# The first modulation by blocks of columns, with the K and Q units stepping by channel tile

## The diff under test

The 2048 columns are loaded in four blocks of 512 instead (the shift and the scale of two channel tiles each), from rows of 256 columns, with the first K and Q weights between them. The eight x tiles are transposed first. For each block TensorE multiplies all eight row tiles, ScalarE copies, TensorE transposes, VectorE adds the bias and makes shift and scale of two channel tiles, which are then split. The K unit takes two channel tiles, then the next block's columns are multiplied, and the Q unit takes the same two channel tiles, the next block's transpose standing between its two steps. So Q is projected before the phase end, no longer behind it. The sample tokens' part of `h` is made with the rest of the channel tile instead of once for all, and the copies of `h` in full precision move to rooms that held x.

```diff
@@ -299,12 +300,12 @@
             last.then_inc(unit_done, 1)
 
 
-        ada_ring = [cut(2048 * i, 2048) for i in range(6)]
-        h_f32 = [cut(T * i, T) for i in range(3)]
+        ada_ring = [cut(4096 * i, KD, 2, 256) for i in range(3)]
+        h_f32 = [mix[:, i, :] for i in range(4)]
         xs_tile = cut(12288, 1024, rows=TS)
         vec_rows, c_rows = cut(13312, P, rows=NV), cut(13312 + P, P, rows=NC * KD)
         junk = cut(13568, 1024)
-        mod_rows = cut(14592, 512)
+        first_cols = cut(14592, P)
         ff_w = cut(15104, KD, FH)
         c_pad = cut(15168, KD, 32)
         squares = cut(15424, 1024)
...
@@ -591,8 +592,12 @@
                 sp.dma_start(xall[:, t, :], xp_v[:, t, :]).then_inc(x_landed[t // 2], 16)
             sp.sem_inc(raw_landed[0], 16)
 
-            def load_ada(k):
-                sp.dma_start(ada_ring[k % 6], ada_v[:, k, 0:2048]).then_inc(ada_landed[k % 6], 16)
+            def load_ada(c):
+                for i in range(2):
+                    for row in range(2):
+                        at = KD * P * row + 256 * c
+                        sp.dma_start(ada_ring[c % 3][:, 4 * i:4 * i + 4, row, :], ada_v[:, 4 * i:4 * i + 4, at:at + 256])\
+                            .then_inc(ada_landed[2 * (c % 3) + i], 16)
 
             def load(n, slot, src, width=P):
                 if not (isinstance(n, int) and n < 2):
@@ -602,14 +607,16 @@
                 sp.dma_start(w_raw[:, slot, :].rearrange("p (k n) -> p k n", n=width), src)\
                     .then_inc(raw_landed[slot], 16)
 
-            for k in range(KD):
-                if k >= 6:
-                    sp.wait_ge(ada_used, k - 5)
-                load_ada(k)
+            load_ada(0)
             load(U_FOX, U_FOX % 2, w_in_v[:, :, O_FK:O_FK + P])
+            load_ada(1)
+            load(U_FOX + 1, (U_FOX + 1) % 2, w_in_v[:, :, O_FQ:O_FQ + P])
+            load_ada(2)
+            sp.wait_ge(ada_used, 2)
+            load_ada(3)
             for g in range(G):
                 for j, off in enumerate((O_FK, O_FQ, O_FV)):
-                    if g or j:
+                    if g or j == 2:
                         n, slot, _ = number(U_FOX, 0, 0, 3 * g + j)
                         load(n, slot, w_in_v[:, :, off + P * g:off + P * g + P])
             def load_heads(first, last):
...
@@ -822,9 +829,6 @@
                 pool.wait_ge(x_norm, step)
                 nc.gpsimd.tensor_tensor(stat[:, first:last], stat[:, first:last], half[:, first:last], ALU.pow)\
                     .then_inc(x_norm, 1)
-            pool.wait_ge(hs_step, 3)
-            nc.gpsimd.tensor_sub(h_lo[:, :, L:T], junk[:, 0:KD * TS].rearrange("p (d t) -> p d t", t=TS),
-                                 h_hi[:, :, L:T].bitcast(F32)).then_inc(hs_step, 1)
             phase_end(pool, "pool", 1)
 
 
...
@@ -1078,19 +1083,22 @@
                 act.wait_ge(h_tr, t + 1)
                 ACTIVATE(x_cols[:, :, P * t:P * t + P], psum[:, 1024 + 1024 * (t % 2):2048 + 1024 * (t % 2)]
                          .rearrange("p (k c) -> p k c", c=P), ACT.Copy).then_inc(h_copied, 1)
-            act.wait_ge(ada_used, KD)
-            ACTIVATE(mod_rows, bank(0), ACT.Copy).then_inc(mod_step, 1)
-            act.dma_start(ff_w, w_in_v[:, :, O_FF:O_FF + FH]).then_inc(vecs_landed, 16)
-            split_hi(act, 1, 1, 16, slot_free=True)
-            act.wait_ge(mod_step, 3)
-            for d in range(KD):
-                ACTIVATE(h_hi[:, d, 0:L], x_cols[:, d, 0:L], ACT.Identity, scale=pre1[:, d, 0:1],
-                         bias=mod[:, d, 0:1]).then_inc(h_raw, 1)
-                if d == 0:
-                    act.wait_ge(hs_step, 2)
-                    ACTIVATE(h_hi[:, :, L:T], junk[:, 0:KD * TS].rearrange("p (d t) -> p d t", t=TS), ACT.Copy)\
-                        .then_inc(hs_step, 1)
-            split_hi(act, 2, 0, 32, slot_free=True)
+                if t == 1:
+                    split_hi(act, 1, 1, 16, slot_free=True)
+            act.wait_ge(first_tr, 1)
+            ACTIVATE(x_cols[:, :, L:T], bank(1).rearrange("p (k c) -> p k c", c=TS), ACT.Copy).then_inc(h_copied, 1)
+            for c in range(KD // 2):
+                act.wait_ge(ada_used, 2 * c + 2)
+                ACTIVATE(first_cols, bank(6, 0, P), ACT.Copy).then_inc(first_copied, 1)
+                act.wait_ge(first_mod, 2 * c + 1)
+                for d in (2 * c, 2 * c + 1):
+                    ACTIVATE(h_hi[:, d, 0:L], x_cols[:, d, 0:L], ACT.Identity, scale=pre1[:, d, 0:1],
+                             bias=mod[:, d, 0:1]).then_inc(h_raw, 1)
+                    if d % 2 == 0:
+                        act.wait_ge(first_mod, 2 * c + 2)
+                        ACTIVATE(h_hi[:, d:d + 2, L:T], mix[:, d % 4:d % 4 + 2, L:T], ACT.Copy).then_inc(first_copied, 1)
+                if c == 0:
+                    split_hi(act, 2, 0, 32, slot_free=True)
             ACTIVATE(lb[:, :], lb_diff[:, :], ACT.Sigmoid)
             ACTIVATE(omlb[:, :], lb_diff[:, :], ACT.Sigmoid, scale=-1.0)
...
@@ -1509,37 +1511,42 @@
                 v.scalar_tensor_tensor(dst[:, :, :], mod[:, row * KD:row * KD + KD, :], 1.0 if plus_one else 0.0, w,
                                        ALU.add, ALU.mult)
 
-            times_norm(pre1, 1, V_N1, True)
-            dve.drain().then_inc(mod_step, 1)
-
-            hs_tmp = junk[:, 0:KD * TS].rearrange("p (d b l) -> p d b l", b=NB, l=LS)
-            dve.wait_ge(hs_step, 1)
-            v.tensor_tensor(hs_tmp, bank(1).rearrange("p (d b l) -> p d b l", b=NB, l=LS),
-                            pre1[:, :, 1:NC].unsqueeze(3).broadcast_to([P, KD, NB, LS]), ALU.mult)
-            dve.drain()
-            v.tensor_tensor(hs_tmp, hs_tmp, mod[:, 0:KD, 1:NC].unsqueeze(3).broadcast_to([P, KD, NB, LS]), ALU.add)
-            dve.drain().then_inc(hs_step, 1)
-            flat = junk[:, 0:KD * TS].rearrange("p (d t) -> p d t", t=TS)
-
-            def h_tile(d):
-
-                if d >= 3:
-                    dve.wait_ge(ff_used, d - 2)
-                v.tensor_scalar(h_f32[d % 3][:, 0:L], x_cols[:, d, 0:L], pre1[:, d, 0:1], mod[:, d, 0:1], ALU.mult,
-                                ALU.add)
-                v.tensor_copy(h_f32[d % 3][:, L:T], flat[:, d, :])
-
-            h_tile(0)
             split_lo(dve, 1, 1)
-            for d in range(KD):
-                if 0 < d and d + 1 < KD:
-                    h_tile(d + 1)
+            dve.wait_ge(h_copied, NT + 1)
+            mod_1 = mod[:, 0:NM1, :].rearrange("p (r m) i -> p r m i", m=KD)
+            bias_1 = vec[:, V_AB:V_AB + NM1].rearrange("p (r m) -> p r m", m=KD)
+            for c in range(KD // 2):
+                two = slice(2 * c, 2 * c + 2)
+                homes = slice(2 * c % 4, 2 * c % 4 + 2)
+                dve.wait_ge(first_tr, c + 2)
+                v.tensor_tensor(mod_1[:, :, two, :],
+                                bank(6, P, 2 * P).rearrange("p (r m x) -> p r m x", m=2, x=32)[:, :, :, 0:NC],
+                                bias_1[:, :, two].unsqueeze(3).broadcast_to([P, 2, 2, NC]), ALU.add)
                 dve.drain()
-                dve.wait_ge(h_raw, d + 1)
-                v.tensor_sub(h_lo[:, d, 0:L], h_f32[d % 3][:, 0:L], h_hi[:, d, 0:L].bitcast(F32)).then_inc(h_split, 1)
-                if d == 0:
-                    h_tile(1)
-            split_lo(dve, 2, 0)
+                v.scalar_tensor_tensor(pre1[:, two, :], mod[:, KD + 2 * c:KD + 2 * c + 2, :], 1.0,
+                                       vec[:, V_N1 + 2 * c:V_N1 + 2 * c + 2].unsqueeze(2).broadcast_to([P, 2, NC]),
+                                       ALU.add, ALU.mult)
+                dve.drain().then_inc(first_mod, 1)
+                if c >= 2:
+                    dve.wait_ge(ff_used, 2 * c - 2)
+                new = mix[:, homes, L:T].rearrange("p d (b l) -> p d b l", l=LS)
+                v.tensor_tensor(new, x_cols[:, two, L:T].rearrange("p d (b l) -> p d b l", l=LS),
+                                pre1[:, two, 1:NC].unsqueeze(3).broadcast_to([P, 2, NB, LS]), ALU.mult)
+                v.tensor_scalar(h_f32[2 * c % 4][:, 0:L], x_cols[:, 2 * c, 0:L], pre1[:, 2 * c, 0:1],
+                                mod[:, 2 * c, 0:1], ALU.mult, ALU.add)
+                dve.drain()
+                v.tensor_tensor(new, new, mod[:, two, 1:NC].unsqueeze(3).broadcast_to([P, 2, NB, LS]), ALU.add)
+                dve.drain().then_inc(first_mod, 1)
+                for d in (2 * c, 2 * c + 1):
+                    if d % 2:
+                        v.tensor_scalar(h_f32[d % 4][:, 0:L], x_cols[:, d, 0:L], pre1[:, d, 0:1], mod[:, d, 0:1],
+                                        ALU.mult, ALU.add)
+                        dve.drain()
+                    dve.wait_ge(h_raw, d + 1)
+                    dve.wait_ge(first_copied, 2 * c + 2)
+                    v.tensor_sub(h_lo[:, d, :], h_f32[d % 4], h_hi[:, d, :].bitcast(F32)).then_inc(h_split, 1)
+                if c == 0:
+                    split_lo(dve, 2, 0)
```

(98 more changed lines are left out.)

## The program it belongs to

```python
def layer(x, c, lw, lb, s0, past):
    mod = (jax.nn.silu(c) @ lw['ada_w'] + lw['ada_b'])[:, None, :]
    sh1, sc1, gt1, sh2, sc2, gt2 = jnp.split(mod, N_MOD, axis=-1)
    h = rmsnorm(x, lw['n1_pre']) * (1.0 + sc1) + sh1
    y, new_state = token_mixer(h, lw, lb, s0, past)
    ...

def token_mixer(h, lw, lb, s0, past):
    ...
    hq, hf, hi, hg, fq, fk, fv, ff, mg = jnp.split(h @ lw['w_in'], SPLIT_IDX, axis=-1)
    ...
    logf = jax.nn.log_sigmoid(ff.astype(jnp.float32) + lw['fox_b_f'].astype(jnp.float32))
    ...
    D = jnp.cumsum(lf_all, axis=1)      # added to the scores of the FoX attention
```

## Where the time went without the edit

| | us |
|---|---|
| median of 3 runs (lowest, highest) | 1908.64 (1907.94, 1910.39) |
| the profiled execution's own time | 1910.25 |
| its span | 1908.8 |
| TensorE (PE) busy | 1824.9 (96%) |
| VectorE (DVE) busy | 1048.4 (55%) |
| ScalarE (ACT) busy | 783.1 (41%) |
| GpSimd (POOL) busy | 246.0 (13%) |
| TensorE busy within the stretch 40 to 48 us | 0.85 of 8.00 |
| TensorE busy within the stretch 88 to 96 us | 6.09 of 8.00 |
| granted TensorE clock, 40 to 48 us and 48 to 56 us (share of full speed) | 0.69, 0.67 |

### Its profile

The page is one execution under the profiler, slowest core; times in us unless marked ns, Lnnn a source line. Parts: engine busy times, 40 slices in busy tenths (PEclk is TensorE's granted clock), DMA queues, the critical chain, the costliest instruction groups (busy, mean ns, idle before and its releaser), DMA issues.

```text
span 1908.8 us, 36545 instructions
## 1 busy us (share of the span) xinstructions
PE 1824.9 (96%) x14184; PEld 1649.2 (86%) x14184; DVE 1048.4 (55%) x1719; ACT 783.1 (41%) x1353; POOL 246.0 (13%) x387
## 2 busy tenths in 40 slices
PE   4999999788999999999999999999999999999997
PEld 2778878566888888888888779999999999999996
DVE  4654354453544553221112466767786878595967
ACT  5545445332432433111112334545555454545453
POOL 2221021232120111111010051000000020000001
PEclk9999999899999999999999999999999999999998
DMA  8111012496222022433333633333324363333334
GB/s 295 33 47 46 24 47 73 137 330 218 56 58 57 22 68 80 133 101 113 117 100 99 189 129 107 82 101 89 98 82 110 89 148 90 90 93 107 89 89 94
DMA packets 225687, 197.07 MB, mean 103 GB/s; under 512 B 11929, under 2 KB 198602, under 8 KB 224522
## 3 DMA queue, kind: packets, MB, share of 16 engines
q1 hardware_dynamic: 205776, 138.77, 25.0%
q0 software_dynamic: 16880, 50.61, 9.2%
q10 hardware_dynamic: 2890, 5.73, 0.8%
HBM read 176.01 MB, written 19.06 MB: 102 GB/s over the span
## 4 chain that ended last, share of the span: by engine, by line
PE 85%; DMA 3%; DVE 3%; issue 2%; ACT 2%; SPq 1%; POOL 1%; PEld 1%; ACTq 1%; POOLq 0%; DVEq 0%; PEldq 0%
PE psum L283 26%; PE psum L2620 20%; PE psum L2631 17%; PE psum L2499 5%; PE psum L2547 3%; PE psum L2230 2%; PE psum L2217 2%; PE psum L2297 1%; DMA work<-in_cache_k 1%; PE psum L2291 1%; PE psum L2472 1%; DMA work<-in_cache_v 1%; DMA w_raw<-in_w_out 1%; PE psum L2192 1%; PE psum L2193 1%
## 5 line engine op out<-in xcount | busy, mean ns | idle before, releaser
L2620 PE MATMUL psum<-h_hi,region_r 128*128 128x272 f32 x2048 | 344.1, 288 | 0.0
L2631 PE MATMUL psum<-region_r 128*128 128x272 f32 x2688 | 339.6, 288 | 0.7 <-DVE region_r L1994 0.4
L2631 PEld LDWEIGHTS psum<-region_r 128*128 128x128 f32 x2688 | 337.9, 188 | 1.6 <-DVE region_r L1994 0.6
L1951 DVE TENSOR_TENSOR region_r<-region,region_r 128x512 fp32r<-128x512 f32 x352 | 242.6, 691 | 152.8 <-ACT region_r L1345 150.4
L2620 PEld LDWEIGHTS psum<-h_hi,region_r 128*128 128x128 f32 x2048 | 291.3, 188 | 0.3 <-DVE region_r L1951 0.2
L1345 ACT ACTIVATE region_r<-region 128x512 fp32r<-128x512 f32 x352 | 220.5, 628 | 170.7 <-PE psum L2631 140.7
L283 PE MATMUL psum<-h_hi,w_hi 128*128 128x288 f32 (+1 forms) x1056 | 239.6, 335 | 2.3 <-issue 1.1
L283 PE MATMUL psum<-h_hi,w_lo 128*128 128x288 f32 (+1 forms) x1056 | 234.1, 330 | 0.0
L283 PE MATMUL psum<-h_lo,w_hi 128*128 128x288 f32 (+1 forms) x1056 | 233.9, 330 | 0.0
L2620 PE MATMUL psum<-h_lo,region_r 128*128 128x272 f32 x1024 | 211.9, 288 | 0.0
L283 PEld LDWEIGHTS psum<-h_hi,w_hi 128*128 128x128 f32 x1056 | 159.1, 189 | 26.9 <-issue 11.7
(11 more groups left out here) (390 smaller groups left out, 2516.5 us busy)
## 6 DMA issues: line engine op xcount, KB each, us to landing
region<-in_w_mlp_up SPq DMA_DIRECT2D x64, 512.0 KB, 5.4
region<-in_w_mlp_down SPq DMA_DIRECT2D x64, 512.0 KB, 5.1
w_raw<-in_w_in SPq DMA_DIRECT2D x44, 512.0 KB, 3.9
work<-in_cache_k SPq DMA_DIRECT2D x64, 256.0 KB, 5.7
work<-in_cache_v POOLq DMA_DIRECT2D x64, 256.0 KB, 5.0
work<-in_ada_w POOLq DMA_DIRECT2D x32, 512.0 KB, 4.4
work<-in_ada_w SPq DMA_DIRECT2D x8, 1024.0 KB, 18.0
out<-work POOLq DMA_DIRECT2D x12, 512.0 KB, 4.5
```

The source lines that it names most:

```text
L1951: v.tensor_sub(ring_lo[n % RING], weight_of(n), ring_hi[n % RING].bitcast(F32)).then_inc(mw_lo, 1)
L2620: last = mm(outs[half], w[n % RING][:, k, :], m[:, 4 * part + k, at:at + H], start=(part == 0 and k == 0 and w is ring_hi and m is h_hi), ...
L2631: done = mm(job_bank(FIRST_BANK[q] + i), w[n % RING][:, k, :], m[k][:, at, :], start=(k == 0 and w is ring_hi and m is high), stop=(k == 3 ...
```

## A guess before measuring

The opening was taken as bound by the phase end and the 27.8 us serial chain behind it; phase end about 90 against 68.5, +21.5, plus a little for lower clock, gave 1930 us, range 1920 to 1938.

## On the chip

Run time went up by 1.2%.

| | before | after |
|---|---|---|
| median (lowest, highest), us | 1908.81 (1907.94, 1910.39), 4 runs | 1931.85 (1931.42, 1936.21), 4 runs |
| span of the profiled execution, us | 1908.8 | 1930.4 |

The change made the kernel slower: ratio 1.0118, 95% interval 1.0103 to 1.0133, or 23 us on the medians and 21.6 us between the two profiled spans.

What follows compares the result with a forecast made beforehand.

Steps and rivals of the forecast that it cites:

- That the barrier sets the end, not TensorE's total of work: Opening: a serial ScalarE and VectorE chain of 27.8 us from the phase end sets the first scores, not TensorE.
- K starts 7 us sooner: Wait before the first channel tile: with a quarter of the modulation ahead, K begins near 41 instead of 47.80 us.
- The sum to the barrier, about 90: Phase end: 41 + K 18 to 21 + Q 12.2 + blocks 9 + transposes 1 + idle 7.5, against 68.5 before.
- The blocks: Modulation matmuls on TensorE before the phase end: 1.8 us each by columns, taken as 3 for 64 weight switches; 9 in all.
- The K steps: K unit on TensorE before the phase end: 18 to 21 us.
- the lower granted clock: After TensorE's idle time under the chain behind the phase end: a little more time lost, no figure given.
- The wait in each turn: Copy, transpose, VectorE and split of each new block, some 4 us over 1.5 of Q: 2.5 idle, three times.
- The way to the other side: Opening and later stages: blocks at 1.8, no idle, late start absorbed, seven microseconds survive, 1902 us; faster by over 0.2%: 0.05.

## Looking back

### Why the prediction was right

**The cause of the result.** The change put the serial turnaround of each modulation block (copy, transpose, VectorE's sums, split), and the whole Q unit, in front of the barrier between two phases (the phase end), and a chain of ScalarE and VectorE work of 28 us starts only behind that barrier. That barrier came at 90.11 us instead of 68.55, 21.56 us later, and the first scores and the end of the profiled execution moved by the same 21.6. The time went from 1908.81 to 1931.85 us. Issuing each block one pair of channel tiles earlier, and nothing else, gave 1917.96, with the barrier at 75.19; that and Q back behind the barrier 1904.54, with the barrier at 63.87, under the kernel before (1909.61 beside it).

**That the barrier sets the end, not TensorE's total of work.** Right. The prediction read from the kernel before that the chain from the barrier to the scores takes 27.8 us with Q and V beneath. In seven traces, with barriers from 63.87 to 90.11 us, the distance to the first score matmul stayed at 27.9 to 28.0 us. Moving 12 us of Q from under that chain to the front of it leaves a hole: in the changed kernel TensorE waits 8.03 and 4.78 us there, before 2.30.

**K starts 7 us sooner.** Right: 39.76 against 47.80, 8.04 us. It is the gain that the change was made for, and the kernel with both repairs (blocks earlier, Q behind the barrier), which keeps it, is 5 us faster than the one before.

**The sum to the barrier, about 90.** Right in its mechanism, each term being there; that the total (90.11) was met to a fraction of a microsecond is luck, since the terms were off in both directions. The blocks were put at 3 us each, a guess for their switches of weights, and measured 1.89, 3.3 us less over three. K's start was put at 41 and came 1.2 us sooner. The K steps were put at 18 to 21 us and took 24.45, since the step behind each of the three waits ran slow (its first three matmuls of K in 1.28, 1.23 and 1.18 us, where 0.76 is usual). So the lower granted clock was reckoned only behind the barrier, where no loss can be told (from the first scores to the MLP 1061.8 us, before 1061.7), and not in front of it, where it took the K steps 3.5 us over the top of their range. The wait in each turn, some 4 us of turnaround with 1.5 us of Q beneath, was put at 2.5 and is 2.31.

**The way to the other side.** The prediction's case for a faster kernel had three parts: blocks at 1.8 us, no waits between them, and a late start absorbed by later stages. The first came true (1.89), the second did not (three waits of 2.31), and the case falls on the third: with the blocks issued earlier and the waits between them gone (1917.96) the kernel is still slower, as Q is in front of the barrier, which comes 6.6 us late, and no stage behind absorbed it.

**What the sum does not say.** Its terms don't come off one by one. Q stood in it at 12.2 us, but with Q put back behind the barrier and the blocks left alone, the kernel took 1931.87 us in one set of runs and, in another, 1930.33 against 1932.77 for the change beside it. The Q steps lie under each turnaround (4.5 us when bare) for 3.4 us, and TensorE's clock stays higher; without them the granted clock between 60 and 74 us fell from 0.88 to 0.76, and a pair of K steps took 7.00 us instead of 6.03. Only once the turnaround is hidden does the place of Q show its price: 11.3 us at the barrier, 13.4 us in time. The 2 us between the two, and the sample attention that is 3 to 5 us longer at a lower mean clock in some of these kernels, stay open.

### What to carry to other kernels

Before work is interleaved ahead of a barrier, look at what stands behind it: if a serial chain of other engines starts there, TensorE work moved in front costs its length, less what fills a wait there, and the same work behind it is free as long as it fits under the chain (in the kernel before, Q and V did, with 2.3 us to spare). When a stage is cut into blocks to start early, issue each block one step before its result is needed, since the copy, transpose and split of a block (4.5 us here) are paid per block, where the whole was paid once. And undo the parts of a change in pairs as well as one at a time: here putting Q back alone showed nearly nothing, because the other part's waiting took its place.

### What was not expected of the hardware

- Each of the three waits of 2.31 us in the changed kernel was followed by a stretch at the lower clock, and that stretch began behind the wait, not in it. The forget gate's eight matmuls at 53.75 still took 0.65 us, the rate of full clock, and the matmuls right behind them 1.28 us for three, against 0.76. The windows view has a granted clock (third number from the end) of 1.00 for the first stretch and 0.50 for the second, the lower of the two levels (1.2 GHz, with 2.4 the other):

```profile
53.75:54.35 0.60, 0.60 (x9) 0.14 (x9) 0.60 (x1) 0.00 (x0) 0.00 (x0) 1.00 0.00 0
54.40:57.40 3.00, 3.00 (x13) 2.34 (x17) 1.32 (x2) 0.00 (x0) 0.00 (x0) 0.50 0.01 3
```

The second trace of the changed kernel shows the same behind its waits of 2.31 and 2.32 us. A wait of 1.38 us ahead of K, with the blocks issued earlier, was followed by no slow step, at a granted clock of 1.00. No run varied the length of a wait alone.
- Small matmuls were cheaper than feared. A block of 64 recorded matmuls, each 32 columns of weights against 128 columns, took 1.89 us from its first to the next instruction, 29.5 ns each, and hardly more than a quarter of the old eight tiles (64 matmuls of 512 columns, 7.28 us, of which 1.82 is a quarter). The Trainium skill, "TensorE: Matmul & The Clock Gate", section "Wait — 56ns, not 53.3ns?", has starts of matmuls no nearer than about 25 ns however small they are; the 29.5 ns lie just above that, which agrees.
- The loads ran slower once their rows were narrower: in a stretch of weight loads only (30 to 44 us) the changed kernel moved 341 GB/s in rows of 1 KB and 512 B, where the kernel before moved 421 GB/s between 16 and 30 us, nearly all of it in rows of 8 KB (the modulation). That the width of the rows is the reason isn't shown, since no run changed it alone. It cost nothing here, as TensorE waited for no block's load.
